# First attention: rotary queries summed to 64 rows, and rotary score products and projection placed on halves of the TensorE array

### What is the reference?

```python
def apply_rope(x, cos, sin):
    half = MLA_ROPE // 2                                   # 64 // 2
    x1, x2 = x[..., :half], x[..., half:]
    return concatenate([x1 * cos - x2 * sin, x2 * cos + x1 * sin], -1)

q = (c_q @ w_q_up).reshape(B, L, 16, 192)
q_nope, q_rope = q[..., :128], apply_rope(q[..., 128:], cos, sin)
s = einsum('bqhd,bkhd->bhqk', q_nope, k_nope) + einsum('bqhr,bkr->bhqk', q_rope, k_rope)
p = softmax(where(causal, s * 192 ** -0.5, -inf))
o = einsum('bhqk,bkhd->bqhd', p, v)
```

### Which lines change?

`rotate` now also does the sum, so that the rotated query has 64 rows, and the two query tiles of a pair stand on different halves of the partitions: tiles 1 and 3 in rows 0 to 63, tiles 0 and 2 in rows 64 to 127 (256 columns instead of 512). For this the piece "qr" is projected in eight products instead of two: for the plain and the swapped dimensions, for each half of the contraction, one with 64 weight columns onto PSUM partitions 0 to 63 (tokens of the odd tiles) and one onto 64 to 127 (tokens of the even tiles), 256 columns each. A table in that layout (256 KB) is appended to the constants in DRAM and loaded by one more DMA of SyncE behind the loads of the key and latent weights; VectorE waits once for it. The rotary score products contract 64 rows, each in its tile's half. Scores 3 and 2 are merged into `score_pair`: first the plain products of both, then the rotary ones of tile 3 (272 keys), tile 2 (400 keys), tile 3 (256 keys), and one signal of 2 at the end. Scores 1 and 0 stay where they were.

```diff
@@ def _tables(): @@
-    c = np.zeros((P, CONST_W), np.float32)
+    c = np.zeros((P, CONST_W + SEQ), np.float32)
...
+    tok = N_META + np.arange(SEQ).reshape(2, 2, P)
+    at = [tok[:, 1].ravel(), tok[:, 0].ravel()]
+    c[:, CONST_W:] = np.concatenate([np.concatenate([np.concatenate([cos[:, a], cos[:, a]]),
+                                                     np.concatenate([-sin[:, a], sin[:, a]])], axis=1) for a in at])
@@ buffers of the attention @@
-        qr_b = [scr[:, j * HB + SEQ:j * HB + 2 * SEQ] for j in range(2)]
+        qr_b = [scr[:, j * HB + SEQ:j * HB + SEQ + 2 * P] for j in range(2)]
+        ropet = scr[:, 14 * D:14 * D + SEQ]
+        qr_t = scr[:, 14 * D + SEQ:15 * D]
@@ def mla_sp(sp): @@
                 sp.dma_start(o, src).then_inc(s["md_in"], 16)
+            sp.dma_start(ropet, t["tables"][:, CONST_W:CONST_W + SEQ]).then_inc(s["rt_in"], 16)
             sp.wait_ge(*up("md_mm", 4))
@@ def piece(h, kind, part=None): @@
-                elif kind in ("qn", "qr"):
-                    c = 0 if kind == "qn" else P
+                elif kind == "qn":
                     for k in range(2):
-                        ins = mm(o, wq_pair(p)[:, j, k, c:c + P], cq[:, k, :], start=(k == 0), stop=(k == 1))
+                        ins = mm(o, wq_pair(p)[:, j, k, 0:P], cq[:, k, :], start=(k == 0), stop=(k == 1))
+                elif kind == "qr":
+
+                    for part in range(2):
+                        for k in range(2):
+                            tiles = cq[:, k, :].rearrange("p (a t n) -> p a t n", t=2, n=P)
+                            w = wq_pair(p)[:, j, k, P + 64 * part:P + 64 * part + 64]
+                            for r in range(2):
+                                ins = mm(PS[64 * r:64 * r + 64, b_, 256 * part:256 * part + 256]
+                                         .rearrange("p (a n) -> p a n", a=2), w, tiles[:, :, 1 - r, :], start=(k == 0),
+                                         stop=(k == 1))
@@ scores @@
-            def score(n, q):
-                j = n % 2
+            def score_free(n, q):
                 if q == 0:
                     pe.wait_ge(*up("ex", order_no(n, 2)))
                 elif n > 0:
                     pe.wait_ge(*up("ex", order_no(n - 1, 0 if q == 2 else q)))
-                x = slice(q * P, (q + 1) * P)
-                for a_, b_ in (((0, 272), (272, 528)) if q == 3 else ((0, KEYS[q]),)):
-                    mm(scores(q)[:, a_:b_], qn_b[j][:, x], kn_b[j][:, a_:b_], start=True, stop=False)
-                    ins = mm(scores(q)[:, a_:b_], qr_b[j][:, x], krr[:, a_:b_], start=False, stop=True)
-                ins.then_inc(s["sc"], 1)
+
+            def score_nope(n, q, a, b):
+                mm(scores(q)[:, a:b], qn_b[n % 2][:, q * P:(q + 1) * P], kn_b[n % 2][:, a:b], start=True, stop=False)
+
+            def score_rope(n, q, a, b):
+                r, c = 64 * (1 - q % 2), q // 2
+                return mm(scores(q)[:, a:b], qr_b[n % 2][r:r + 64, c * P:(c + 1) * P], krr[r:r + 64, a:b], start=False, stop=True)
+
+            def score(n, q):
+                score_free(n, q)
+                score_nope(n, q, 0, KEYS[q])
+                score_rope(n, q, 0, KEYS[q]).then_inc(s["sc"], 1)
+
+            def score_pair(n):
+
+                score_free(n, 3)
+                for a, b in ((0, 272), (272, 528)):
+                    score_nope(n, 3, a, b)
+                score_free(n, 2)
+                score_nope(n, 2, 0, KEYS[2])
+                score_rope(n, 3, 0, 272)
+                score_rope(n, 2, 0, KEYS[2])
+                score_rope(n, 3, 272, 528).then_inc(s["sc"], 2)
@@ the head loop @@
-                score(n, 3)
-                score(n, 2)
+                score_pair(n)
@@ def mla_dve(dve): @@
             def rotate(h):
                 dve.wait_ge(*up("pj", piece_no(h, "qr")))
-                V.tensor_tensor(qr_b[h % 2], PS[:, piece_bank(piece_no(h, "qr")), :], rope[:, N_META:L], ALU.mult)\
-                    .then_inc(s["prot"], 1)
+                link(V.tensor_tensor(qr_t, PS[:, piece_bank(piece_no(h, "qr")), :], ropet, ALU.mult))
+                V.tensor_tensor(qr_b[h % 2], qr_t[:, 0:2 * P], qr_t[:, 2 * P:4 * P], ALU.add).then_inc(s["prot"], 1)
...
+            dve.wait_ge(*up("rt_in", 16))
             rotate(0)
@@ start of the program @@
-            sp.dma_start(CT[:, :], t["tables"]).then_inc(s["const_in"], 16)
+            sp.dma_start(CT[:, :], t["tables"][:, 0:CONST_W]).then_inc(s["const_in"], 16)
```

More of the change, by code:

```diff
@@ L414, in two_blocks @@
             gout_ev go_sq go_acc go_ms go_rstd gres mres act_chain2 dve_chain2 msq mms mrstd mhn md_in md_mm
-            krt krf krr lat latsq lms lrs latn mh0 mh1 pj pev ex sc mx pn pt tr pv ogm zs act_chain3 dve_chain3
+            rt_in krt krf krr lat latsq lms lrs latn mh0 mh1 pj pev ex sc mx pn pt tr pv ogm zs act_chain3 dve_chain3
             cx_in ii0 ii1 ii2 ii3 small_in tab2_in dat doe osr glog_e gln gdx knat2_d gds gexp_in gexp gqk
```

### What does the profiler show before the change?

The page is one execution under the profiler, slowest core; times in us unless marked ns, Lnnn a source line. Parts: engine busy times, 40 slices in busy tenths (PEclk is TensorE's granted clock), DMA queues, the critical chain, the costliest instruction groups (busy, mean ns, idle before and its releaser), DMA issues.

```text
span 2210.5 us, 37553 instructions
## 1 busy us (share of the span) xinstructions
PE 2138.7 (97%) x16377; PEld 1596.8 (72%) x16377; DVE 981.9 (44%) x1935; ACT 727.8 (33%) x1404; POOL 0.2 (0%) x4
## 2 busy tenths in 40 slices
PE   6999999999999998899999999999999999999999
PEld 5788888888887885455555566585675478888888
DVE  2554554554553103223333214563266555456522
ACT  4434334334332213444434225432544330000000
POOL 0000000000000000000000000000000000000000
PEclk9999999999999998999999999999999999999999
DMA  5322222222222221111121132111000314332230
GB/s 180 89 67 83 81 69 81 79 71 81 77 72 83 74 81 52 48 34 34 41 79 39 38 99 60 59 40 58 19 1 0 89 43 138 89 93 79 72 124 20
DMA packets 200606, 150.09 MB, mean 68 GB/s; under 512 B 16361, under 2 KB 198123, under 8 KB 200059
## 3 DMA queue, kind: packets, MB, share of 16 engines
q1 hardware_dynamic: 200442, 147.69, 22.5%
HBM read 143.41 MB, written 4.26 MB: 67 GB/s over the span
## 4 chain that ended last, share of the span: by engine, by line
PE 92%; DVE 4%; ACT 3%; issue 1%; DMA 0%; SPq 0%; DVEq 0%; ACTq 0%
PE PS L2548 15%; PE PS L1785 12%; PE PS L1795 6%; PE PS L773 5%; PE PS L710 5%; PE PS L451 4%; PE PS L1541 4%; PE PS L1543 3%; PE PS L1716 3%; PE PS L716 3%; PE PS L1546 2%; PE PS L834 2%; PE PS L753 2%; PE PS L754 2%; PE PS L2676 1%; PE PS L2664 1%
## 5 line engine op out<-in xcount | busy, mean ns | idle before, releaser
L2548 PE MATMUL PS<-hn_all,ring 128*128 128x264 f32 x1536 | 398.0, 394 | 0.0
L2548 PEld LDWEIGHTS PS<-hn_all,ring 128*128 128x128 f32 x1536 | 276.8, 190 | 45.4 <-issue 3.7
L710 PE MATMUL PS<-hn_all,ring 128*128 128x512 f32 x256 | 115.0, 592 | 0.0
L773 PE MATMUL PS<-big,ring 128*128 128x256 f32 (+1 forms) x384 | 111.8, 450 | 0.0
L773 PEld LDWEIGHTS PS<-big,ring 128*128 128x128 f32 x384 | 72.6, 190 | 35.1 <-issue 28.1
L451 PE MATMUL PS<-big,ring 128*128 128x264 f32 x416 | 92.7, 386 | 0.0
L1541 PE MATMUL PS<-ring,hn_all 128*128 128x256 f32 x384 | 89.5, 386 | 2.5 <-ACT scr L1982 2.5
L916 ACT ACTIVATE scr<-PS,scr 128x528 f32<-128x528 f32 (+1 forms) x64 | 34.7, 542 | 165.8 <-DVE scr L1053 165.6
L451 PEld LDWEIGHTS PS<-big,ring 128*128 128x128 f32 x416 | 79.0, 190 | 13.5
L1785 PE MATMUL PS<-scr 128*128 128x256 f32 x352 | 84.0, 380 | 1.8 <-DVE scr L2289 1.7
L710 PEld LDWEIGHTS PS<-hn_all,ring 128*128 128x128 f32 x256 | 47.5, 190 | 50.8 <-issue 46.4
(11 more groups left out here) (497 smaller groups left out, 3793.3 us busy)
## 6 DMA issues: line engine op xcount, KB each, us to landing
ring<-in_w_mod SPq DMA_DIRECT2D x24, 1024.0 KB, 5.4
ring<-in_gdn_w_in SPq DMA_DIRECT2D x16, 1024.0 KB, 5.4
ring<-in_w_in SPq DMA_DIRECT2D x12, 1024.0 KB, 5.4
hn_all<-in_w_ffn_in SPq DMA_DIRECT2D x22, 512.0 KB, 5.3
ring<-in_w_ffn_in SPq DMA_DIRECT2D x22, 512.0 KB, 5.2
ring<-in_mla_w_in SPq DMA_DIRECT2D x9, 1024.0 KB, 5.4
ring<-in_gdn_w_in SPq DMA_DIRECT2D x16, 512.0 KB, 5.0
ring<-in_gdn_w_out SPq DMA_DIRECT2D x8, 1024.0 KB, 6.7
```

Source lines behind the costliest of these rows:

```text
L710: ins = mm(o, wz_pair(p)[:, k, j * P:(j + 1) * P], hq[:, k, :], start=(k == 0), stop=(k == KD - 1))
L773: ins = mm(PS[:, MOUT[j % 2], x], wslot(m % 4, P, 16)[:, k, :], oq[:, k, x], start=(k == 0), stop=(k == 15))
L2548: ins = mm(o, wslot(slot_, 256)[:, k, m * P:(m + 1) * P], hn[:, k, b * HALF:(b + 1) * HALF], start=(k == 0), stop=(k == KD - 1))
```

### What were the times without the change?

| | |
|---|---|
| device time, median of 3 | 2211.93 us (2209.61 to 2214.18) |
| profiled execution: span from its first to its last instruction | 2210.5 us (the page lists no other time for this execution) |
| mean granted TensorE clock | 0.990 |
| busy: TensorE matmul / weight load | 2138.7 us (97%) / 1596.8 us (72%) |
| busy: VectorE / ScalarE / GpSimd | 981.9 us (44%) / 727.8 us (33%) / 0.2 us |
| DMA, mean over the span | 68 GB/s |
| head loop of the first attention | from 904.89 us into the span to some 1265 us |

### What was predicted before the run?

TensorE was taken to set the pace, busy 335.64 of 342.00 us in the head loop. Fifteen heads at +1.04 us (15.6), 0.4 for the last and 0.6 for the first "qr" gave +16.7, 2228.6 us; range 2219 to 2240.

### Faster or slower?

Change in run time: +0.91%.

The changed kernel takes 2231.36 us (median of 4, 2229.13 to 2232.42) against 2211.76 us: a ratio of 1.0091, 95% interval 1.0077 to 1.0105, slower. At another time (the last experiment) it took 2231.51 against 2210.01 us, 1.0101 (1.0084 to 1.0118). The profiled execution took 2229.13 us with a span of 2227.4 us, at a mean granted clock of 0.991. Forecast were 2228.6 us and a span of 2227.2 us.

What follows compares the result with a forecast made beforehand.

Steps and rivals of the forecast that it cites:

- overlap of tiles 3 and 2, and one trip: `score_pair`: row-half overlap saves 0.667 us, one change into the 64-row shape and back costs 0.40; -0.27 us per head.
- trips of scores 1 and 0: Scores 1 and 0: each lone 64-row rotary product changes array shape and back, 0.36 us each; +0.71 us per head.
- entry of "qr": Piece "qr": emptying the array 0.10 us and first weights about 0.05 on entering the column-group shape; +0.15 us per head.
- sum on VectorE, in the hole before "kb": `rotate`: a second VectorE instruction, 0.42 us plus a chained step of 0.03, delays "kb"; +0.45 us per head.
- The rule that settled the sign: TensorE: each trip into the 64-row shape and back costs 0.36 to 0.42 us, even with a single half used.
- Rival D: Score trips and "qr" entry: shape changes are hidden and cost 0; -3.5 us, 2208.4 us; chance 0.09.
- C: Rotary pair: no overlap of the row halves; +10.7 us, 2239.3 us; chance 0.06.
- E: 64-row products occupy all rows, no overlap or shape change, only `rotate` counts; +7.2 us, 2219.1 us; chance 0.04.
- What I cost at nothing: Priced at zero: tile 3's softmax 0.85 us later, tile 2's wait on the previous head's exponential, the new DMA, the wider table.
- Rival B: Rotary pair and "qr": records start in list order, also over tiles; 5 us more, 2233.7 us; chance 0.08.

Runs made afterwards that it cites:

- the last experiment: No edit: the kernel before executed once, the changed kernel four times; 2231.51 against 2210.01 us, ratio 1.0101.
- unpaired run: Changed kernel with scores 3 and 2 issued one after the other again, each plain product followed by its rotary product on 64 rows; 2256.58 us.
- full-row run: Changed kernel with the rotary products of scores 1 and 0 contracting all 128 rows instead of 64; 2225.27 us.
- early-bank run: Changed kernel with the rotary multiplication signalling by itself, and piece "kb" waiting for that instead of for the sum; 2225.55 us.
- the run with eight records listed first: Changed kernel with the pair's rotary products listed tile 3, 3, 2, and all "qr" products of column group 0 ahead of group 1; 2249.71 us.
- four-record run: Changed kernel with the "qr" projection listed as two products of one column group, then two of the other, in turn; 2231.91 us.
- one-trip run: Changed kernel with all four scores at the head's start, rotary products together, and "kb" released by the multiplication; 2207.20 us, ratio 0.9984 to the kernel before.

### Why was the prediction right?

Its steps, against what they measured, per head:

| step | forecast | measured | by |
|---|---|---|---|
| overlap of tiles 3 and 2, and one trip | -0.27 | about -0.27 | 1.08 us to z for 0.881 of columns, and the first z weights; unpaired run: 1.46 for the overlap and two trips |
| trips of scores 1 and 0 | +0.71 | 0.69 | full-row run |
| entry of "qr" | +0.15 | 0.15 to 0.17 | 1.88 us for 1.71 (0.10 of the exit in it), 0.10 ahead |
| sum on VectorE, in the hole before "kb" | +0.45 | 0.43 to 0.45 | early-bank run |
| sum of a head | +1.04 | +1.03 | chain |
| attention in all | +16.7 | +16.6, second pair of traces +15.5 | chain |

- The rule that settled the sign was read from the second block's own rows: the price of a shape was there before the attention had any 64-row product. Rival D fell with the full-row run, C with the unpaired one, E with both.
- The rotary projection, with the 0.10 us of exit taken off its 1.88, took 1.78 us to its end for 1.76 forecast, and "kb" started 1.42 us after that for 1.40.
- What I cost at nothing stayed there. The softmax of tile 3 begins at 1024.29, 2.84 us after its head's start at 1021.45, against 1.98 (1017.85 - 1015.87), 0.86 later as forecast, and no turn waits for VectorE. The new DMA delays nothing in the chain.
- Rival B, starts in list order, was turned down for the right order of the list and for too wide a reason. The prediction said that a row half "doesn't wait for the other's place in it". That holds for the orders of the changed kernel, but the run with eight records listed first shows that it isn't free of the list: the second group begun 0.92 us late. The rule of the Trainium skill ("TensorE: Matmul & The Clock Gate", Part 3, "The mechanism": strict order of starts and ends, also over tiles) is contradicted for the starts by the pair of the run with the reordered lists, where tile 2's first record, listed fifth, began 0.01 us after tile 3's first, and by the four-record run; the truth lies between it and what I wrote. Ends are modelled in these traces and can't decide.
- The median moved by 19.6 us and the profiled span by 16.9. The sum was made for the span, and there it is off by 0.2 us. Part of that closeness is luck: in the second pair of traces the span moved by 17.4 us and the median by 21.5, since prologue and later part move by 1 to 2 us between executions. What repeats, to 0.01 us, is the price of a head. The rest of the median's move isn't in either trace of the changed kernel; that it lies outside the attention is likely, as every traced head of a kernel takes the same time, but not shown.

### What carries over to other kernels?

Halving the contracted rows of a float32 product saves nothing by itself on TensorE; it saves only the columns that run beside another product, and each stay in another array shape costs about 0.35 to 0.4 us here, some 210 to 240 columns. So count the stays first: collect all small-shape products of a step in one, and leave any that would stand alone in the full shape. And when an eviction becomes two instructions, let the one that reads PSUM free the bank.

### What had not been expected

*How far TensorE runs ahead.* In the two reordered runs a product for another part of the array passed three older records that had not begun, and did not pass four or more. Listed in alternation or in short runs, nothing is lost (0 to 0.05 us); listed in two long blocks, 0.91 us of 1.71 were.

*A stall in code that no edit touched.* All seven edited kernels have a hole of 2.3 or 2.6 us in the second block, in a run of 128 tiny products, that neither trace of the kernel before and neither of the changed one has. (The shorter stall at 1466 us, told above, is there in both traces of the changed kernel, and in six of the edited ones at 1.2 to 1.6 us.) Timeline of TensorE in the full-row run, and the same place in the changed kernel:

```profile
1506.97 1.03 PE L1634 MATMUL PS<-big 64*32 64x32 f32 x98
...
1510.59 0.35 PE L1634 MATMUL PS<-big 64*32 64x32 f32 x30 [2.58 <-issue]
```

```profile
1514.63 1.28 PE L1632 MATMUL PS<-big 64*32 64x32 f32 x128
```

The stages of the full-row run (stretch, length, busy us per engine, clock, DMA share, GB/s) show the DMA engines all but full in it, with 1 MB of weights that SyncE issued at 1506.98:

```profile
1508.00:1512.00 4.00, 1.42 (x40) 0.95 (x39) 0.42 (x3) 0.32 (x1) 0.00 (x0) 0.99 0.88 262
```

No semaphore released the hole. Behind it the clock is granted at the 1.2 GHz level while TensorE is busy all the time, 3 us of 512-column products at 0.50 (the clock falls there in six of the seven; in the one-trip run it stays at 1.00):

```profile
1512.00:1515.00 3.00, 3.00 (x5) 1.35 (x4) 2.93 (x6) 0.25 (x1) 0.00 (x0) 0.50 0.02 5
```

This is why the totals of single executions say less than their head periods. In the full-row run the part behind the heads is 952.4 us instead of 947.8, and the first z piece comes at 882.7 instead of 880.2: 10.9 us won in the heads, less 4.6 and 2.5, are the 3.9 that the total shows. In the early-bank run it is 6.5 won, 4.0 lost behind, 1.1 won ahead: 3.6. The hole would also explain the two groups of the changed kernel's times, 2229 and 2234 us, and so the 3 us by which its median moved more than its trace; but no execution of the upper group was profiled, so that is argued and not shown. That TensorE's instructions arrive late there, because the same DMA engines bring them, is a guess, but the traces speak for it. In all seven the hole comes at the same place of TensorE's list, behind the 98th of the 128 products. And in all seven a packet of 16 KB in the queue that the trace calls "instruction" starts within 0.05 us of the moment TensorE stops, and takes 0.94 to 1.31 us; in the changed kernel's first trace such packets start at 1512.57 and 1518.97, and none during these products. The weight load alone doesn't do it: in the changed kernel too it is issued within 0.1 us of the first of these products, and the DMA engines are then as busy (1.00 from 1516 to 1519) while TensorE runs on, though with large products. That the late packet is the cause isn't tested; moving the weight load by a few us would.
